# Attention of a hybrid backbone: the order of value tiles, value copies and filling tiles at the seams of its two halves

## What was changed

On PE, value tile 6 is computed ahead of scores 0 and 1 instead of behind them; the wait for the value copies stands behind scores 2; the first filling tile stands ahead of turn 6 and any other behind turn 7. On ACT, tile 6 is evicted ahead of exponent 0, and tile 7 behind exponent 1, as before; in the first half the evictions of the second half's tiles 0 and 1 are moved between the last heads and the last o_hi. On DVE, tile 6 is taken ahead of the first maxima, and tiles 0 and 1 of the second half ahead of and between the last two o_lo.

```diff
--- before.py
+++ after.py
@@ -545,6 +545,7 @@
             for i in range(done, 6):
                 tile(half, i)
 
+            tile(half, 6)
             pe.wait_ge(taken.sem, taken.at(L, t0 + 6 + AHEAD))
             pe.wait_ge(q_even.sem, q_even.at(L, 2 * half + 2))
             pe.wait_ge(q_odd.sem, q_odd.at(L, 2 * half + 2))
@@ -598,18 +599,22 @@
 
             scores(0)
             scores(1)
-            tile(half, 6)
             tile(half, 7)
-            pe.wait_ge(taken.sem, taken.at(L, t0 + 8 + AHEAD))
-            pe.wait_ge(v_ready.sem, v_ready.at(L, 2 * half + 2))
             for h in range(HALF):
                 if h + 2 < HALF:
                     scores(h + 2)
+                if h == 0:
+                    pe.wait_ge(taken.sem, taken.at(L, t0 + 8 + AHEAD))
+                    pe.wait_ge(v_ready.sem, v_ready.at(L, 2 * half + 2))
+                if h == HALF - 2:
+
+                    pe.wait_ge(exped.sem, exped.at(L, base + HALF - 1))
+                    fill[0]()
                 turn(h)
-                if h >= HALF - 2 and len(fill) > h - (HALF - 2):
-                    fill[h - (HALF - 2)]()
                 if h >= 2 and h % 2 == 0:
                     output(h // 2 - 1)
+            for tile_ in fill[1:]:
+                tile_()
             output(HALF // 2 - 1)
 
         def fourier(pe, L):
@@ -763,8 +768,8 @@
 
         def attention_act(L, act, refill, half):
             t0 = STAGES[f"heads{half}"][0]
-            def evict(i):
-                t = t0 + i
+            def evict(half, i):
+                t = STAGES[f"heads{half}"][0] + i
                 b = head_bank(half, t)
                 refill(L, t, t // RING, t % RING)
                 if i in (0, 2):
@@ -782,8 +787,8 @@
                                    flat[:, b * 512:b * 512 + 1024].rearrange("p (s h n) -> p s h n", s=4, h=4), ACT.Copy)\
                        .then_inc(v_ready.sem, 1)
 
-            for i in range(6):
-                evict(i)
+            for i in range(2 * half, 7):
+                evict(half, i)
             base = half * HALF
 
             def exponent(h):
@@ -808,15 +813,18 @@
                 act.activation(prob_t[:, (base + h) % 3, :], flat[:, 2048:2048 + PROB], ACT.Copy).then_inc(p_out.sem, 1)
 
             exponent(0)
-            evict(6)
             exponent(1)
-            evict(7)
+            evict(half, 7)
             for h in range(HALF):
                 out_turned(h)
                 if h + 2 < HALF:
                     exponent(h + 2)
+                if h == HALF - 1 and half == 0:
+                    evict(1, 0)
                 if h >= 3 and h % 2:
                     o_hi(L, base // 2 + h // 2 - 1)
+            if half == 0:
+                evict(1, 1)
             o_hi(L, base // 2 + HALF // 2 - 1)
 
         def o_hi(L, b):
@@ -1001,8 +1009,8 @@
 
         def attention_dve(L, dve, link, split, tick_taken, half):
             t0 = STAGES[f"heads{half}"][0]
-            def take(i):
-                t = t0 + i
+            def take(half, i):
+                t = STAGES[f"heads{half}"][0] + i
                 b = head_bank(half, t)
                 dve.wait_ge(used.sem, used.at(L, t + 1))
                 if i in (0, 2):
@@ -1031,8 +1039,8 @@
                     tick_taken()
                 split(L, t, t // RING, t % RING)
 
-            for i in range(6):
-                take(i)
+            for i in range(2 * half, 7):
+                take(half, i)
             base = half * HALF
 
             def o_lo(b):
@@ -1061,8 +1069,7 @@
             maxima(0)
             maxima(1)
             even(0)
-            take(6)
-            take(7)
+            take(half, 7)
             for h in range(HALF):
                 if h:
                     even(h)
@@ -1070,7 +1077,11 @@
                     maxima(h + 2)
                 if h >= 4 and h % 2 == 0:
                     o_lo(base // 2 + h // 2 - 2)
+            if half == 0:
+                take(1, 0)
             o_lo(base // 2 + HALF // 2 - 2)
+            if half == 0:
+                take(1, 1)
             o_lo(base // 2 + HALF // 2 - 1)
 
         block = ctx.enter_context(nc.Block())
```

## What the kernel has to compute

```python
kv = jnp.einsum("bkr,rhd->bkhd", ckv, w_kv_up.reshape(KV_LORA, MLA_HEADS, QK_NOPE + V_DIM))
k_nope, v = kv[..., :QK_NOPE], kv[..., QK_NOPE:]
...
s = (jnp.einsum("bqhd,bkhd->bhqk", qn, k_nope)
     + jnp.einsum("bqhr,bkr->bhqk", qp, kpe))
pr = jax.nn.softmax(s.astype(jnp.float32) * ATTN_SCALE, axis=-1).astype(v.dtype)
return jnp.einsum("bhqk,bkhd->bqhd", pr, v)
```

## Where the time went without the edit

| | |
|---|---|
| time, median of 3 runs | 2090.97 us (2089.59 to 2093.38) |
| profiled execution, its own time | 2092.27 us |
| span of the trace | 2090.7 us |
| PE busy | 1880.2 us, 90% |
| PE weight loads busy | 1703.0 us, 81% |
| DVE busy | 1101.0 us, 53% |
| ACT busy | 876.9 us, 42% |
| PE, share of the chain that ended last | 64% |
| mean granted PE clock | 0.958 |
| granted PE clock, 355 to 375 us / 375 to 395 us | 0.83 / 1.00 |

### Its profile

One profiled execution on the slowest core, in us unless ns is written; L12 is line 12 of the kernel. 1 busy time (PEld: TensorE's weight loads), 2 busy tenths in 40 slices (PEclk: granted clock), 3 DMA queues, 4 the chain that ended last, 5 costly groups with the idle time before them and its releaser, 6 DMA issues.

```text
span 2090.7 us, 32337 instructions
## 1 busy us (share of the span) xinstructions
PE 1880.2 (90%) x11226; PEld 1703.0 (81%) x11226; DVE 1101.0 (53%) x1801; ACT 876.9 (42%) x1500; POOL 35.0 (2%) x56
## 2 busy tenths in 40 slices
PE   5978998889999989999989689988899997999995
PEld 3955897669979779999969478966797996999995
DVE  3667444563314477467365755355542346763754
ACT  3544434563323454344354354355533234443432
POOL 1000000000000000000000000000000000000000
PEclk9989999999999999999989899989999998999998
DMA  7410333123424534434454003332132344334331
GB/s 291 161 64 21 121 101 121 31 71 123 129 91 142 185 138 124 158 121 130 150 191 130 34 33 110 121 100 61 66 129 91 141 161 182 113 111 129 121 120 62
DMA packets 56031, 244.60 MB, mean 117 GB/s; under 512 B 6336, under 2 KB 6416, under 8 KB 52080
## 3 DMA queue, kind: packets, MB, share of 16 engines
q1 hardware_dynamic: 49824, 181.43, 27.7%
q0 software_dynamic: 6096, 61.71, 7.6%
HBM read 239.15 MB, written 3.96 MB: 116 GB/s over the span
## 4 chain that ended last, share of the span: by engine, by line
PE 64%; issue 19%; DVE 10%; ACT 5%; DMA 1%; DVEq 0%; ACTq 0%; POOL 0%; POOLq 0%
PE ps L1178 17%; PE ps L1179 17%; PE ps L1180 17%; PE ps L565 3%; PE ps L624 2%; DVE rstd L1601 1%; PE ps L638 1%; PE ps L594 1%; ACT w_hi L1365 1%; DVE wide L1605 1%; ACT region L759 1%; PE ps L475 1%; DMA region<-in_ada 1%; PE ps L503 1%; PE ps L442 1%
## 5 line engine op out<-in xcount | busy, mean ns | idle before, releaser
L1365 ACT ACTIVATE w_hi<-raw 128x1024 fp32r<-128x1024 f32 x344 | 365.3, 1062 | 828.9 <-PE ps L1180 828.2
L1178 PE MATMUL ps<-h_hi,w_hi 128*128 128x384 f32 x1632 | 556.7, 341 | 21.7 <-DVE h_lo L1593 21.0
L1179 PE MATMUL ps<-h_lo,w_hi 128*128 128x384 f32 x1632 | 553.3, 339 | 0.0
L1180 PE MATMUL ps<-h_hi,w_lo 128*128 128x384 f32 x1632 | 553.0, 339 | 0.0
L1589 DVE TENSOR_TENSOR w_lo<-raw,w_hi 128x1024 fp32r<-128x1024 f32 x248 | 304.5, 1228 | 406.9 <-ACT w_hi L1365 371.5
L1178 PE MATMUL ps<-in_hi,w_hi 128*128 128x384 f32 x992 | 344.1, 347 | 34.2 <-DVE in_lo L831 10.6
L1179 PE MATMUL ps<-in_lo,w_hi 128*128 128x384 f32 x992 | 340.7, 343 | 0.0
L1180 PE MATMUL ps<-in_hi,w_lo 128*128 128x384 f32 x992 | 340.6, 343 | 0.0
L1178 PEld LDWEIGHTS ps<-h_hi,w_hi 128*128 128x128 f32 x1632 | 309.7, 190 | 24.9 <-issue 16.0
L1179 PEld LDWEIGHTS ps<-h_lo,w_hi 128*128 128x128 f32 x1632 | 309.9, 190 | 0.5 <-issue 0.3
L1180 PEld LDWEIGHTS ps<-h_hi,w_lo 128*128 128x128 f32 x1632 | 309.6, 190 | 0.0
(11 more groups left out here) (210 smaller groups left out, 1754.2 us busy)
## 6 DMA issues: line engine op xcount, KB each, us to landing
raw<-in_weights SPq DMA_DIRECT2D x346, 512.0 KB, 3.5
region<-in_ada POOLq DMA_DIRECT2D x20, 2048.0 KB, 8.6
wide<-in_ada POOLq DMA_DIRECT2D x2, 1536.0 KB, 7.0
region<-in_ada POOLq DMA_DIRECT2D x2, 1536.0 KB, 7.2
region<-in_consts POOLq DMA_DIRECT2D x2, 1152.0 KB, 5.8
region<-in_state POOLq DMA_DIRECT2D x2, 1024.0 KB, 10.3
region<-in_ada POOLq DMA_DIRECT2D x4, 512.0 KB, 8.6
out_state<-wide POOLq DMA_DIRECT2D x4, 512.0 KB, 2.9
```

What stands on the lines that cost most here:

```text
L1178: pe.matmul(out, ah, bh, start=start, stop=False)
L1179: pe.matmul(out, ah, bl, start=False, stop=False)
L1180: m = pe.matmul(out, al, bh, start=False, stop=stop)
L1365: act.activation(w_hi[:, j % AHEAD, :], raw[:, nxt, :], ACT.Copy).then_inc(hi_made.sem, 1)
```

## Expected

TensorE was taken to carry attention's path, standing still at the seams of the halves for evictions and weight splits. Leads 16, middle seams 10 and last seams 2 sum to 28 us: 2091 - 28 = 2063 us, range 2048 to 2079.

## Timing with the edit

Change in run time: -1.5%.

The changed kernel takes 2060.02 us (median of 4 runs, 2057.22 to 2063.33) against 2090.54 us for the kernel before in the same comparison, a ratio of 0.9852 (95% interval 0.9831 to 0.9874): 30.5 us faster, where 28 were forecast.

A forecast was written before the change was run, and what follows sets the result against it.

The forecast's parts named there:

- tile 6 starts at the end of its split: Lead, ahead of scores 0: tile 6 can start at 359.79, when its w_lo is finished, and fill 1.3 us.
- about half of the slow clock comes back: Lead, first twelve score matmuls: 2.8 us lie in a slow clock, about half expected back; net about 4 us a lead.
- the early eviction of tile 6 shortens the wait ahead of scores 2: Lead: TensorE's second wait shrinks as tile 6 is evicted before the exponentials; against it, a 1.23 us split before the maxima.
- The forecast of 16 us for the four leads: Leads of attention: net about 4 us each, four leads, 16 us.
- 1.9 us and 3.7 us of waits in the middle and a little clock: Middle seam: waits ahead of turn 6 and for the split go, less ACT queue friction: 5 us, two layers 10 us.
- the last seam 2 us: Last seam of each layer: gains only part of the 1.9 us wait, 1 us each, 2 us.
- The sum: Whole kernel: leads, middle seams and last seams together gain 28 us, giving 2063 us.
- The way to slower: Leads: split and late tile 7 copy delay exponents over 2 us each, value copies queue; near 2098 us, slower chance 0.03.

## Review

### Why the prediction was right, and where its steps were not

The forecast was 28 us faster; measured were 30.5. The main cause: at the seams of attention TensorE, which carries the path, stood still for evictions and splits, and often came out of such a wait at the 1.2 GHz level. The new order gives it other work there. Of the 28.9 us that attention lost in the two traces, 12.0 lie in the four leads, where most of it is the clock, 12.4 in the two middle seams and 4.4 in the two last seams, where most of it is waits that are gone. A lead here runs from VectorE's first copy of a key tile to the third turn. By what TensorE did, 17.2 us were idle time (43.6 to 26.5) and 11.7 us busy time of the very same matmuls (199.6 to 187.9).

**Lead: tile 6 starts at the end of its split, 1.3 us earlier.** Right. TensorE waits 1.45 us ahead of tile 6 where it waited 2.76 us ahead of the scores.

**Lead: about half of the slow clock comes back, 4 us a lead in all.** Too small for the clock, too large for the rest. The twelve score matmuls took 6.33, 6.32, 4.98 and 4.98 us before and 3.19 in all four leads after. Fourteen useless matmuls in the wait ahead of the scores, with nothing moved, brought them to 3.29 us and the kernel from 2089.4 to 2080.6 us. In the traces they brought the four leads from 111.5 to 97.2 us, where the lead's change alone has 98.4 and the whole change 99.5. At the full clock a lead takes 24.2 to 24.4 us in the old order and 23.6 to 23.8 in the new, so the order itself is worth about 0.5 us a lead. The forecast had 1.4 us of clock in its 4 us, and so 2.6 us of shorter waits: the two misses offset each other, which is luck. By the launches the clock's share is smaller, 8.8 us (5.4 to 12.5) of the 17.2 (11 to 23) that the lead's change alone measured; the profiled launch with the useless matmuls was its fastest. Part of the clock is lost again in the changed kernel: its granted clock is 0.51 between 434 and 438 us, behind the first turn of the second half, and the leads of its second halves take 25.9 us, not 23.8.

The Trainium skill, "TensorE: Matmul & The Clock Gate", section "What's actually happening", says that the clock is held to half by a monitor of recent activity, and that its window runs freely instead of starting with the work. The useless matmuls agree with the first (0.53 and 0.50 became 1.00 between 361 and 367 us). For the second: in the first lead of layer 1 the kernel before and the one with only the filling tile moved run the same instructions behind the same wait (2.76 and 2.74 us), and the twelve score matmuls took 6.33 us in one and 4.97 in the other, which agrees.

**Lead: the early eviction of tile 6 shortens the wait ahead of scores 2, against a split of 1.23 us ahead of the maxima.** Wrong: the early copy gains nothing. With tile 6 moved on TensorE alone, and copies and splits left in place, the kernel took 2074.1 us (15.3 gained), against 2072.2 for the whole lead, a difference that the runs don't resolve. In the traces the first turn starts 17.4 us after VectorE's first copy of a key tile with TensorE's order alone and 17.5 us in the changed kernel, 22.3 before. The wait of 2.73 us ahead of scores 2 is 0.77 us in the changed kernel, and 1.70 us of it stand ahead of the first turn instead. The price was larger than 1.23 us: VectorE's maxima start 3.7 us behind the start of the scores in place of 1.7, and that takes back what the earlier copy gives. The forecast of 16 us for the four leads met 17.2, and 12.0 in the trace of the whole change.

**Seams: 1.9 us and 3.7 us of waits in the middle and a little clock, 10 us; the last seam 2 us.** The mechanism was right, the size too small: the seams' change alone gained 17.4 us (0.9896 to 0.9947, so 11 to 22 us), where 12 had been forecast. In its trace the two middle seams gain 12.5 us, the two last seams 4.2, and 4.4 us lie in the leads of the second halves, whose scores ran at the full clock (3.29 us for twelve, behind a wait of 2.74 us). The last seam was priced at 1 us each although its wait ahead of turn 6 is as long as the middle one's, 1.95 us, and all of it went. In the middle the wait for w_lo went from 3.7 us to none, with 1.6 us for the last y_lo come up a tile later, the one ahead of turn 6 from 1.9 us to none. The two parts differ: the earlier filling tile alone gave 6.0 us, and no clock in sum. It kept the full clock through the tile, but TensorE then stood 3.7 us for w_lo, and ran at 0.50 behind it. The earlier evictions and splits alone gave 9.0 us by the ratio; in the trace 5.0 us of it in the middle seams, where they remove that wait, and 4.1 us in leads that they don't touch. No run shows why the clock was high there.

**The sum.** 28 for 30.5 is closer than its terms. In the trace of the whole change the leads gave 12.0 us for a forecast of 16, the middle seams 12.4 for 10, the last seams 4.4 for 2: the misses offset each other. Alone, the lead and the seams each measured more than was forecast (17.2 for 16, 17.4 for 12), and together less than their sum of 34.6. Idle gains of the two added up (18.3 us against 17.2 together); the clock's did not (16.6 us against 11.7 together). With one profiled launch of each, the latter is a reading and not proven.

**The way to slower**, exponents held back by more than 2 us in each lead, did not come: the second turn starts 21.3 us after VectorE's first copy of a key tile, where it was 25.2 (first lead of layer 1). The delay of the maxima is there, 1.9 us, and the second turn waits 1.34 us for its evened probabilities where it waited 0.43, but it starts earlier all the same.

What stays open: what decides whether a given wait is followed by a low clock. No run gave one wait several lengths or several places with all else left alone.

### What to carry to other kernels

Where the carrying engine waits for copies at a seam, look for a later tile whose inputs are already made and whose bank is free, and put it into the wait; price it by the idle time plus the slow matmuls behind the wait, since in the leads here they were the larger part. Fix the longest wait of the seam together with the smaller ones: with a wait of 3.7 us left standing, holding the clock up ahead of it showed no gain in busy time in the one launch traced. Check with useless matmuls in the wait what part of a gain is the clock, before giving it to the order of copies.

### What the runs showed of the hardware

- Work added to TensorE, in its waits ahead of the scores, made the kernel 8.8 us faster: 56 useless matmuls, 2.62 us for each fourteen.
- With work in the wait ahead of the scores, useful or not, the twelve score matmuls took 3.19 to 3.29 us in all 16 leads traced (four kernels). Behind a wait of 2.7 to 2.8 us they took 4.97 to 6.34 us in 12 leads and 3.29 us in 4. The length of a wait alone doesn't tell what the clock does behind it.
- A wait of 3.74 us in the kernel before was followed by a clock of 1.00 between 414 and 418 us, and one of 3.7 us in the kernel with only the filling tile moved by 0.50. There a low stretch removed in one place came back in another.
- The same instructions behind the same wait, at the first lead of layer 1, took 6.33 us in one launch and 4.97 in another: what a slow stretch costs at one place is not a constant of the kernel.
